# A hybrid decoder trunk: the forgetting attention with two heads on the two halves of the partitions

**Profile.** How to read it: one execution, slowest core, us unless ns; L and a number is a source line. 1 busy time by engine, 2 the same in 40 slices (tenths; PEclk the granted TensorE clock), 3 DMA queues, 4 the chain that set the end, 5 groups by cost and what they waited for, 6 DMA issues and landing times.

```text
span 2348.8 us, 35114 instructions
## 1 busy us (share of the span) xinstructions
PE 2266.7 (97%) x14164; PEld 1737.2 (74%) x14164; DVE 1130.9 (48%) x2214; ACT 895.8 (38%) x1496; POOL 920.6 (39%) x978
## 2 busy tenths in 40 slices
PE   7989999999999999999999899999999999999999
PEld 7877888986595785655697778889866958866556
DVE  4377243634427225767433771446153371277763
ACT  5333225613424433353443332156143343344441
POOL 2166113223724511565433542122245245017563
PEclk9999999999999999999999999999999999999999
DMA  4100232240100111300421003322301001122003
GB/s 158 41 20 20 91 112 90 73 144 1 36 20 1 52 48 65 135 1 1 145 73 40 20 20 91 137 65 90 126 1 37 19 1 52 59 78 111 1 1 135
DMA packets 92018, 141.30 MB, mean 60 GB/s; under 512 B 18352, under 2 KB 65488, under 8 KB 91856
## 3 DMA queue, kind: packets, MB, share of 16 engines
q1 hardware_dynamic: 91856, 139.05, 17.3%
HBM read 105.48 MB, written 33.55 MB: 59 GB/s over the span
## 4 chain that ended last, share of the span: by engine, by line
PE 86%; DVE 9%; ACT 3%; issue 2%; POOL 0%; DMA 0%; SPq 0%; ACTq 0%; DVEq 0%
PE psum L255 40%; PE psum L524 15%; PE psum L1442 6%; PE psum L1425 4%; PE psum L1404 3%; PE psum L1430 3%; PE psum L1428 3%; PE psum L1390 3%; PE psum L774 2%; DVE gla_A L797 2%; PE psum L1449 1%; DVE gla_E L737 1%; PE psum L1042 1%; PE psum L1828 1%; DVE mla_nm L1563 1%
## 5 line engine op out<-in xcount | busy, mean ns | idle before, releaser
L209 POOL TENSOR_TENSOR w_lo<-w_raw,w_hi 128x512 fp32r<-128x512 f32 (+3 forms) x240 | 320.3, 1360 | 757.0 <-ACT w_hi L194 757.0
L255 PE MATMUL psum<-h_hi,w_hi 128*128 128x512 f32 x768 | 203.9, 406 | 0.0
L255 PE MATMUL psum<-h_hi,w_lo 128*128 128x512 f32 x768 | 196.8, 396 | 0.0
L255 PE MATMUL psum<-h_lo,w_hi 128*128 128x512 f32 x768 | 195.2, 394 | 0.0
L194 ACT ACTIVATE w_hi<-w_raw 128x2048 fp32r<-128x2048 f32 (+2 forms) x64 | 114.5, 1788 | 184.1 <-PE psum L524 161.7
L255 PE MATMUL psum<-w_hi,h_hi 128*128 128x256 f32 (+3 forms) x1280 | 183.6, 286 | 0.0
L1637 POOL TENSOR_TENSOR mla_acc<-mla_acc,mla_p 128x512 f32<-128x512 f32 (+3 forms) x160 | 153.5, 977 | 74.1 <-ACT mla_p L1496 74.1
L255 PE MATMUL psum<-w_lo,h_hi 128*128 128x256 f32 (+3 forms) x1280 | 179.4, 283 | 0.0
L255 PE MATMUL psum<-w_hi,h_lo 128*128 128x256 f32 (+3 forms) x1280 | 179.4, 283 | 0.0
L1637 POOL TENSOR_TENSOR fox_acc<-fox_acc,fox_p 128x512 f32<-128x512 f32 (+3 forms) x160 | 150.7, 960 | 73.1 <-ACT fox_p L1496 72.7
L255 PEld LDWEIGHTS psum<-w_hi,h_hi 128*128 128x128 f32 x1280 | 165.4, 192 | 6.0 <-issue 5.8
(11 more groups left out here) (333 smaller groups left out, 4426.2 us busy)
## 6 DMA issues: line engine op xcount, KB each, us to landing
w_raw<-in_w_in_dram SPq DMA_DIRECT2D x38, 1024.0 KB, 5.4
out_dram<-x_rows SPq DMA_DIRECT2D x64, 512.0 KB, 2.7
x_rows<-out_dram SPq DMA_DIRECT2D x56, 512.0 KB, 5.3
w_raw<-in_w_out_dram SPq DMA_DIRECT2D x16, 1024.0 KB, 6.3
x_first<-in_x_dram SPq DMA_DIRECT2D x8, 512.0 KB, 7.3
x_rows<-in_x_dram SPq DMA_DIRECT2D x8, 512.0 KB, 5.3
w_raw<-in_w_in_dram SPq DMA_DIRECT2D x2, 1088.0 KB, 10.0
w_raw<-in_w_in_dram SPq DMA_DIRECT2D x2, 1056.0 KB, 5.1
```

What stands on the lines that cost most here:

```text
L209: last = pool.tensor_tensor(self.w_lo[c["set"]][:, at], self.w_raw[c["set"]][:, at], self.w_hi[c["set"]][:, at].bitcast(F32), ALU.subtract)
L255: last = pe.matmul(o, lhs, rhs, start=(kk == 0 and n == 0), stop=(kk == KT - 1 and n == 2))
```

**Starting point.**

| | before |
|---|---|
| median of 3 runs | 2348.63 us (2347.94 to 2350.26) |
| profiled execution's own time | 2350.63 us |
| its span | 2348.8 us |
| PE busy | 2266.7 us (97%) |
| PEld busy | 1737.2 us (74%) |
| DVE, ACT, POOL busy | 1130.9, 895.8, 920.6 us |
| granted TensorE clock | 0.991 |
| stretch 564 to 640 us (most of `att1`, layer 0), busy | PE 72.75, PEld 40.32, DVE 43.24, ACT 34.30, POOL 48.28 us |
| stretch 726 to 790 us (most of `att0`, layer 0), busy | PE 62.25, PEld 33.69, DVE 36.97, ACT 29.43, POOL 41.47 us |

**Task.**

```python
def causal_block_attention(q, k, v, log_decay_cum=None):
    scale = q.shape[-1] ** -0.5
    ...
        s = jnp.einsum('bqhd,bkhd->bhqk', q[:, lo:hi], k[:, :hi]) * scale
        if log_decay_cum is not None:
            s = s + (cum[:, :, lo:hi, None] - cum[:, :, None, :hi])
        mask = (lo + jnp.arange(Q_BLOCK))[:, None] >= jnp.arange(hi)[None, :]
        p = jax.nn.softmax(jnp.where(mask, s, -jnp.inf), axis=-1)
        outs.append(jnp.einsum('bhqk,bkhd->bqhd', p, v[:, :hi]))

def fox_mixer(q, k, v, f_logit, b_f, g_q, g_k):
    qh = rms_norm(split_heads(q, HEAD_DIM), g_q).astype(f32)   # 8 heads of 64
    kh = rms_norm(split_heads(k, HEAD_DIM), g_k).astype(f32)
    log_f = jax.nn.log_sigmoid(f_logit.astype(f32) + b_f.astype(f32))
    cum = jnp.cumsum(log_f, axis=1)
    o = causal_block_attention(qh, kh, vh, cum)
```

**Patch.**

`FoxAttention` replaces `Attention` for mixer B; mixer C keeps `Attention`. The two heads of a pair lie on partitions 0 to 63 and 64 to 127 of one tile, so one transpose turns both. The decay of the key is the bias of the exponent. The maxima come by a fourth product (`all_rows` by `eq`), and the decays for the first scores by a second one (`pick` by `cum_row`), whose rows a DMA lays out once a layer. The turned scores have three banks in place of two; the first scores have one bank for each head, so a pair of them waits until both maxima of the pair before are taken. GpSimd no longer blanks operand rows.

```diff
-        self.q = k.area("fox_q", A_FQ, [P, HH, TT, FOX_D])
-        self.kk = k.area("fox_k", A_FK, [P, HH, TT, FOX_D])
+        self.q = k.area("fox_q", A_FQ, [P, TT, HALF_W])
+        self.kk = k.area("fox_k", A_FK, [P, TT, HALF_W])
...
+class FoxAttention:
+    PR, SB, KB = 6, 3, 3
+    MISC = 7
+    PRE = {(1, 0): 0, (1, 1): 1, (1, 4): 2, (1, 5): 3}
+    SCORES = {(0, 0): [(1, 2), (1, 3)], (0, 1): [(1, 4), (1, 5)], (0, 2): [(1, 6), (1, 7)],
+              (1, 3): [(2, 0)], (1, 4): [(2, 1)], (1, 5): [(2, 2)], (1, 6): [(2, 3)], (1, 7): [(3, 0), (3, 1)],
+              (2, 0): [(3, 2), (3, 3)], (2, 1): [(3, 4), (3, 5)], (2, 2): [(3, 6), (3, 7)]}
...
+    def score_pe(self, pe, i, n):
...
+        if v >= 1:
+            pe.wait_ge(self.max_done.sem, self.max_done.at(2 * v))
+        for a in range(2):
+            r = self.rows(a)
+            pe.matmul(k.psum[:, self.SB + a, :w], self.q[2 * p + c][r, 0, x * P:(x + 1) * P], self.kk[2 * p + part][r, 0, :w],
+                      start=True, stop=False)
+        for a in range(2):
+            r = self.rows(a)
+            pe.matmul(k.psum[:, self.SB + a, :w], self.fox.pick[r, 2 * self.half.half + p, :],
+                      self.fox.cum_row[r, part * BANK:part * BANK + w], start=False, stop=True).then_inc(self.scores.sem, 1)
...
+    def scores_turned(self, pe, i, kb):
...
+        if u >= 2:
+            pe.wait_ge(self.exp_done.sem, self.exp_done.at(u - 1))
...
+        out = [k.psum[:, (u + a) % self.KB, lo:] for a in range(2)]
+        for a in range(2):
+            pe.matmul(out[a], kk[self.rows(a), 0, keys], q[self.rows(a), 1, lo:], start=True, stop=False)
+        for a in range(2):
+            pe.matmul(out[a], kk[self.rows(a), 0, keys], q[self.rows(a), 0, lo:], start=False, stop=False)
+        for a in range(2):
+            pe.matmul(out[a], kk[self.rows(a), 1, keys], q[self.rows(a), 0, lo:], start=False, stop=False)
...
+        for a in range(2):
+            last = pe.matmul(out[a], self.fox.all_rows[self.rows(a), :], self.eq[i % 2][self.rows(a), lo:], start=False,
+                             stop=not diagonal)
...
+    def exponent(self, act, i, kb, a):
...
+        act.activation(self.p[:, u % self.PR, lo:], self.k.psum[:, u % self.KB, lo:], ACT.Exp,
+                       bias=self.k.cum[:, kb, head:head + 1]).then_inc(self.exp_done.sem, 1)
...
 def open_fox(pe, att, unit, product, banks_free):
...
     att.score_pe(pe, 0, 0)
+    product(pe, 2, 1)
     att.score_pe(pe, 0, 1)
-    product(pe, 2, 1)
+    product(pe, 2, 2)
     att.score_pe(pe, 0, 2)
+    product(pe, 3, 0)
     att.score_pe(pe, 0, 3)
-    product(pe, 2, 2)
-    att.score_pe(pe, 0, 4)
-    att.score_pe(pe, 0, 5)
-    att.turn(pe, 0, 4)
...
+    att.score_pe(pe, 1, 0)
...
+    att.turn_max(pe, 0)
+    att.score_pe(pe, 1, 1)
...
         k.wait_unit(pool, L, "gB1", 1, 1)
-        for i in range(3):
-            a.att1.blank_rows(pool, i)
+        a.fox.tables_pool(pool)
```

More of the change, by code:

```diff
@@ L101, in __init__ @@
         self.rope_gain = self.at("mla_rope_gain", c + 3584, [P, 2, ROPE])
-        self.fox_gain = [self.at(f"fox_{x}_gain", c + 3840 + 32 * i, [FOX_D, 1]) for i, x in enumerate("qk")]
+        self.fox_gain = [self.at(f"fox_{x}_gain", c + 3840 + 32 * i, [P, 1]) for i, x in enumerate("qk")]
         self.mla_gain = [self.at(f"mla_{x}_gain", c + 3904 + 32 * i, [MLA_D, 1]) for i, x in enumerate("qk")]
@@ L1137, in __init__ @@
         self.bias = k.area("fox_b", t + 1024, [P, HEADS])
-        n = {"fox_loaded": 48, "fox_handover": 2, "fox_logs": 1, "cum_product": 1, "cum_done": 1}
-        self.loaded, self.handover, self.logs, self.product, self.cum_done = (Signal(k, a, b) for a, b in n.items())
+        self.cum_tok = k.area("fox_cum_tok", t + 1088, [P, P], F32R)
+        self.cum_row = k.area("fox_cum_row", A_GATE0, [P, SEQ], F32R)
+        self.pick = k.area("fox_pick", A_GATE0 + 4096, [P, HH, P], F32R)
+        self.all_rows = k.area("fox_all_rows", A_GATE0 + 6144, [P, P], F32R)
+        n = {"fox_loaded": 80, "fox_handover": 2, "fox_logs": 1, "cum_product": 1, "cum_done": 1, "cum_turned": 1,
+             "cum_copied": 1, "fox_tables": 3, "cum_rows_in": 16 * HEADS}
+        (self.loaded, self.handover, self.logs, self.product, self.cum_done, self.cum_turned, self.cum_copied, self.tables,
+         self.rows_in) = (Signal(k, a, b) for a, b in n.items())
     def load(self, sp):
@@ L1145, in load, with load_rows, tables_pool, turn_cum @@
             for g, name in zip(self.k.fox_gain, ("fox_g_q", "fox_g_k")):
-                sp.dma_start(g[:HEAD, :], d[name][self.layer].rearrange("(p a) -> p a", a=1)).then_inc(self.loaded.sem, 16)
+                for a in range(2):
+                    sp.dma_start(g[a * HEAD:(a + 1) * HEAD, :], d[name][self.layer].rearrange("(p a) -> p a", a=1))\
+                      .then_inc(self.loaded.sem, 16)
+    def load_rows(self, sp):
+        sp.wait_ge(self.cum_copied.sem, self.cum_copied.at(1))
+        sp.wait_ge(self.tables.sem, self.tables.at(1))
+        for h in range(HEADS):
+            r = h // 2 + HEAD * (h % 2)
+            sp.dma_start(self.cum_row[r:r + 1, :].bitcast(F32).rearrange("o (t q) -> o t q", q=P),
+                         self.cum_tok[h:TT * HEADS:HEADS, :].bitcast(F32))\
+              .then_inc(self.rows_in.sem, 16)
+    def tables_pool(self, pool):
+        pool.memset(self.cum_row[:, :].bitcast(F32), 0.0).then_inc(self.tables.sem, 1)
+        pool.memset(self.all_rows[:, :].bitcast(F32), 1.0).then_inc(self.tables.sem, 1)
+        pool.tensor_copy(self.pick[:, :, :], self.k.max_rows[:, :].unsqueeze(2).to_broadcast([P, HH, P]))\
+            .then_inc(self.tables.sem, 1)
+    def turn_cum(self, pe):
+        k = self.k
+        pe.wait_ge(self.cum_done.sem, self.cum_done.at(1))
+        pe.transpose(k.psum[:TT * HEADS, 4, :P], k.cum[:, :, :].rearrange("p t h -> p (t h)"), k.ident[:, :])\
+          .then_inc(self.cum_turned.sem, 1)
+    def copy_cum(self, dve):
+        dve.wait_ge(self.cum_turned.sem, self.cum_turned.at(1))
+        dve.tensor_copy(self.cum_tok[:TT * HEADS, :], self.k.psum[:TT * HEADS, 4, :P]).then_inc(self.cum_copied.sem, 1)
     def logs_dve(self, dve, link):
         k = self.k
[L1150 to L1154, removed]
+        q_gain = k.fox_gain[0]
+        dve.wait_ge(self.loaded.sem, self.loaded.at(80))
+        link(dve.tensor_scalar(q_gain[:, :], q_gain[:, :], HEAD ** -0.5, None, ALU.mult))
         k.evacuated(dve, self.layer, "fv1", TT - 1)
@@ L1213, in evac @@
             dst = self.q if name == "fq" else self.kk
-            act.activation(dst[:, :, t, :HEAD], ps[:, :HALF_W].rearrange("p (h e) -> p h e", e=HEAD), ACT.Copy)\
-               .then_inc(k.evac_sem["act"], 1)
+            act.activation(dst[:, t, :], ps[:, :HALF_W], ACT.Copy).then_inc(k.evac_sem["act"], 1)
     def heads(self, x):
-        return x[:, :, :, :].rearrange("p h t e -> p (h t) e")[:, :, :HEAD]
+        return x[:, :, :].rearrange("p t (h e) -> p (t h) e", e=HEAD)
     def square_act(self, act, i):
@@ L1237, in scale_dve @@
     def scale_dve(self, dve, i):
[L1239 to L1243, removed]
         dve.wait_ge(self.rstd_ready.sem, self.rstd_ready.at(i + 1))
@@ L1981, in __init__ @@
         self.half1, self.half0 = FoxHalf(k, layer, 1), FoxHalf(k, layer, 0)
[L1982 to L1986, removed]
+        self.att1 = FoxAttention(k, self.fox, self.half1, self.sgB, self.before_att1)
+        self.att0 = FoxAttention(k, self.fox, self.half0, self.sgB, self.att1.wait_y)
         self.lat = Latent(k, layer)
@@ L1996, in __init__ @@
                         rows([12288, 28672, 32832, 0, 4096, 8192]))
[L1998 to L2004, removed]
     def mla_pair(self, p):
@@ L2149, in tensor_fox @@
     a.fox.sums_pe(pe)
-    for h, n in OUT_GROUPS[1:]:
+    a.outD.group(pe, 0, 1, behind=lambda pe, x: a.fox.turn_cum(pe) if x == 1 else None)
+    for h, n in OUT_GROUPS[2:]:
         a.outD.group(pe, h, n)
@@ L2184, in open_fox @@
     att.score_pe(pe, 0, 0)
+    product(pe, 2, 1)
     att.score_pe(pe, 0, 1)
-    product(pe, 2, 1)
+    product(pe, 2, 2)
     att.score_pe(pe, 0, 2)
+    product(pe, 3, 0)
     att.score_pe(pe, 0, 3)
-    product(pe, 2, 2)
-    att.score_pe(pe, 0, 4)
-    att.score_pe(pe, 0, 5)
-    att.turn(pe, 0, 4)
[L2193 to L2196, removed]
     product(pe, 3, 1)
-    att.turn_max(pe, 0, 0)
-    att.turn(pe, 0, 6)
+    att.score_pe(pe, 1, 0)
     product(pe, 3, 2)
-    att.turn_max(pe, 0, 1)
-    att.turn(pe, 0, 7)
+    att.turn_max(pe, 0)
+    att.score_pe(pe, 1, 1)
 def tensor_mla(pe, k, a):
@@ L2459, in scalar_fox @@
     a.rows_stored(act, a.outD)
-    a.att1.scalar(act, lambda act, i, j: k.round_chunk(act, L, "fq0") if (i, j) == (1, 8) else None)
+    a.att1.scalar(act, lambda act, i, kb: k.round_chunk(act, L, "fq0") if (i, kb) == (1, 4) else None)
     half = a.half0
@@ L2485, in scalar_fox @@
     act.preload_act_table_set("natural_log_exp_and_others")
```

(32 more changed lines are left out.)

286 lines of the change are left out of this document (added).

**Effect.** Change in run time: +1.0%.

The changed kernel takes 2374.55 us (median of 5 runs, 2364.42 to 2377.87) against 2349.49 us for the kernel before: the ratio is 1.010, with a 95% interval of 1.0072 to 1.0127. It is about 25 us slower; 2325 us had been forecast. The profiled execution took 2377.87 us. One of the five runs of the kernel before took 2499.52 us, in a slow state, and is left out of the ratio.

What follows compares the result with a forecast made beforehand. TensorE was taken to bound the kernel where the change acts. Each of four stages would gain 4 us in its body and 2 us in its opening, 24 us in sum, giving 2325 us, between 2288 and 2362 us.

Steps and rivals of the forecast that it cites:

- the gain of 24 us: Whole kernel: a body gains 4 us and an opening 2 us in each of four stages, 4 x 6 = 24 us.
- The two heads overlap on two halves of the rows: Turned scores: two heads' matmuls run side by side, so a full block takes 0.96 us in place of 1.38 us.
- The strongest way to the other side: Row halves don't overlap: eight products cost 1.8 us a block, stage grows 10 to 12 us, kernel about 2392 us; slower 0.19.
- The second waits for two reductions of 0.69 us and the latency: about 12 us, as much as the waits of before.: First scores: seven times a stage two pairs stand together, the second waiting for VectorE's maxima, about 12 us, no more than before.
- A body gains 4 us, the long items 8, the short ones losing 4.: Body of a stage: items of 1024 keys gain some 8 us, short ones lose some 4, leaving 4 us.
- Half the transposes and no blanking give an opening 2 us.: Opening of each stage: half the transposes and no blanking of operand rows save 2 us.

Runs made afterwards that it cites:

- the pairs apart: Changed kernel with a block's two pairs of first scores separated, one ahead of the turned scores, one behind them and before the value products: 2348.52 us, ratio 0.9995.

**Why the prediction was wrong.**

The main cause of the measured outcome, 2374.55 us where 2325 us had been forecast and the kernel before took 2349.49, is TensorE's clock in the forgetting attention. The change made TensorE's products stand still between first scores, the ones made for the row maxima (45.9 us over the kernel in place of 12.3), and around the stretches with these pauses the granted clock fell to its lower level, also while work that is all TensorE's was running. When the pauses were filled with 140 products that nobody reads, the changed kernel went from 2374.55 to 2353.78 us, and the bodies of its four stages (from the first turned score to the last value product), 77.5 to 84.4 us, to 75.5 to 75.7 us. The remaining distance to the kernel before, some 4 us, is not in these bodies, which are 2 us shorter in sum than those of before. So the clock explains why the kernel got slower. That it would not have come to 2325 us at full clock either is a second matter: the pauses, 11.1 us a stage in place of 3.1, took what the overlapping products saved, and of the gain of 24 us some 2 were left.

Point by point:

- *The two heads overlap on two halves of the rows.* Right. A full block of turned scores takes 1.13 us for two heads; I had said 0.96 in place of 1.38. Before, it was 1.59 us (774.34 to 775.93 us in the trace of the kernel before), so the difference, 0.46 us, is close to the forecast 0.42. "The strongest way to the other side", products that don't overlap at about 2392 us, did not happen, though the time came out on that side.
- *"The second waits for two reductions of 0.69 us and the latency: about 12 us, as much as the waits of before."* This is the step that failed first. The wait for the two wide reductions, seven times 1.38 us or 9.7 us a stage for TensorE's products, was sized rightly; "as much as the waits of before" was not. The 10 to 12 us of before are idle time of the weight loads, which run ahead of the products; the products themselves stood for 3.1 us in the first stage, and after the change for 11.1 us. The page of before showed it: the matmuls were busy for 72.75 of the 76 us from 564 to 640. Put into the old kernel alone, this wait (two first scores are issued only when both maxima before them are taken) made it 2395.24 us in place of 2349.49, and cost 8.8 us a stage in the stages that kept full clock; the forecast had this difference at nothing.
- *A body gains 4 us, the long items 8, the short ones losing 4.* At full clock, in the second stage with the waits filled, the items took 15.1, 24.7, 17.4 and 18.3 us; before, 15.6, 29.0, 12.2 and 19.4 us. The long ones gained 5.4 us where 8 had been forecast, the short ones lost 4.7 where 4 had. The third item has six pairs of first scores to make for the item behind it, where before it had eight single ones and the other eight were made in the item ahead. A body gains 0.5 us, not 4. The last item gives a part back at its end, as the rows below show.
- *Half the transposes and no blanking give an opening 2 us.* From the end of the long projection to the first turned score the second stage took 15.8 us before (701.77 to 717.6) and 15.3 us after (711.07 to 726.4). The gain was 0.5 us, and even that does not show between the bodies: from the last value product of the first stage to the first turned score of the second it was 78.4 us before (639.2 to 717.6) and 78.4 us after (648.0 to 726.4).
- *The clock.* I did not forecast it at all: the page of before showed full clock in these slices, and I took it for granted that it would stay. With a gain of 24 us shrunk to about 2 (four times 0.5 us), the clock decided the sign. The term that the forecast left out is what the filled pauses gave back, 20.8 us.

The end of the last item, in the timeline of the changed kernel with the waits filled (first ScalarE's exponents, then GpSimd):

```profile
791.77 0.84 ACT L1934 ACTIVATE fox_p<-psum,fox_cum 128x256 f32<-128x256 f32 x2 [0.85 <-PE psum L1860]
793.41 0.37 ACT L1934 ACTIVATE fox_p<-psum,fox_cum 128x128 f32<-128x128 f32 x1 [0.80 <-PE psum L1860]
794.64 0.37 ACT L1934 ACTIVATE fox_p<-psum,fox_cum 128x128 f32<-128x128 f32 x1 [0.85 <-POOL fox_acc L2054]
```

```profile
782.92 7.90 POOL L2054 TENSOR_TENSOR fox_acc<-fox_acc,fox_p 128x512 f32<-128x512 f32 x6
790.78 1.28 POOL L2059 TENSOR_TENSOR fox_gate<-fox_gate,fox_t 128x512 f32<-128x512 f32 x1
792.01 4.43 POOL L2054 TENSOR_TENSOR fox_acc<-fox_acc,fox_p 128x512 f32<-128x512 f32 x4
```

GpSimd runs without a break at 7.90 / 6 = 1.32 us an addition, two for each block, and is slower than TensorE's block of now (1.13 + 1.01 us for the value products). The six buffers between them hide this until the last exponent, which waits 0.85 us for an addition. TensorE's turned scores of this item are 2.6 us shorter than before (15.6 us against 18.2), and its last value product comes only 1.1 us sooner after the item's start.

How the lower clock becomes time can be read from kernels that share a program. The five runs of the changed kernel took 2364.42 us at a clock of 0.982, 2370.29 at 0.979, 2374.55 at 0.976, 2375.37 at 0.973 and 2377.87 at 0.975. In the profiled one, the bodies hold 17.3 of the 27.0 us of longer span. Another 5.6 us came behind the last of them, where in the second layer's latent attention the clock was 0.60 and 0.72 in two stretches of 10 us, and 3.7 us between the layers' stages; the code there is the same, and no run tells why the clock fell there in this execution. With the waits filled, the clock was 0.83 from 2140 to 2160 us as well, so that fall is not tied to the waits in the forgetting attention. Such time outside the bodies comes and goes: in the profiled executions the span less the bodies was 2044.6 us before, 2054.3 in the changed kernel and 2053.1 with the waits filled, but 2044.9 without the decay products and 2045.8 with each head's first score waiting for its own bank. So the 4 us by which the filled kernel stays behind are not shown to be a price of the change.

The Trainium skill, "TensorE: Matmul & The Clock Gate", A second HAM failure mode: psum-queue depth-cycling, says that a TensorE which idles briefly between groups of products while it goes round its PSUM banks swings between its two clocks and loses throughput to it. By that rule the case agrees: the pauses here are 1.38 us behind a pair of banks, and the clock behind them 0.57. That the fall goes with the pauses and not with the banks is what the filled waits show, where the first scores go round the same two banks and the bodies keep full clock.

What stays open is why the clock held in some stretches and fell in others. In the 15 us of the short item that opens the first stage, the kernel before had TensorE busy for 12.95 us and kept the clock; the changed kernel in which each head's first score waits for its own bank alone had 12.37 us and kept it too, and then lost it in the second short item (10.13 of 12 us busy from 598 to 610 us, clock 0.86), where the kernel before, with 10.86 of 12 us, held 1.00. But the changed kernel itself kept it in its second stage with 10.17 of 15 us, and the kernel before with its waits in pairs lost it in its first stage with 10.68 of 15 us and kept it through its whole second stage with 9.13 of 15 and later 9.52 of 12 us. So the busy time of the stretch alone does not decide it. This last kernel has scores of 128 rows where the changed one has 64; over its four runs its clock was 0.984 to 0.993, with waits as long as those of the changed kernel, at 0.973 to 0.982. Whether products of 64 rows make the fall more likely was not tested by itself: the run with filled pauses kept them all at full clock, but added products of 128 rows.

**What to carry to other kernels.**

When a change shortens TensorE's work in a stretch whose length another engine sets, the saving becomes idle time there, and the idle time can cost the clock of the dense work that follows; look at the granted clock behind such stretches, stage by stage, and in several runs, since the busy time of a stretch did not settle it here. Read a wait from the matmuls and not from the weight loads, which run ahead of them: 10.1 us of waits of the loads stood for 3.1 us of the products. Two banks that hold two heads side by side are one buffer: in the kernel before, waiting for both cost 8.8 us a stage. No run here gave the pair a second pair of banks. Before tearing a schedule apart, fill the suspected pauses with work that nobody reads: if the kernel gets faster with more work, the clock is the cost.

**What the runs showed of the hardware that was not expected.**

- Adding 140 matmuls of 512 columns to a kernel made it 20.8 us faster (2374.55 to 2353.78 us), at a clock of 0.988 to 0.995.
- Taking 192 matmuls away gained some 6 us of time and lowered the clock, from 0.973 to 0.982 in five runs to 0.965 to 0.969 in four.
- Pauses of 1.38 us each, with TensorE busy for 10.3 of 15 us, were followed by 8 us at a mean clock of 0.57 in one stage, and by 8 us at 1.00 in the next stage of the same execution (10.17 of 15 us). No wait of a weight load for a maximum in the first stage was longer than 2.1 us, and none of a product longer than 1.4 us.
- With waits of the same length, 47.6 and 45.9 us of the products over the kernel, the clock was 0.984 to 0.993 where all products have 128 rows and 0.973 to 0.982 where those of the scores have 64.
- The runs of one program with thin stretches can lie far apart: 13 us for the changed kernel (2364.42 to 2377.87) and 19 us with each head's first score waiting for its own bank (2353.67 to 2372.94), against 5.6 us with filled waits (2351.82 to 2357.44). It is no sure sign: with the pairs apart, at 0.983 to 0.987, they lay within 3.4 us (2347.43 to 2350.86).
